# Attention stage: key tiles turned one tile ahead, prompt values and logits moved to the start of a sub-step

## What was changed

Every engine's key work (gather, turn, copy out of PSUM) is shifted two sub-steps ahead (`KLEAD = 2`), with the first key tile and the first near page taken before the loop; the logits of a key tile stay where they were. The signal that frees the near page's ring slot moves from the first logits of a sequence to the first transpose of its second key tile. On TensorE the prompt's `values` and `logits` move to the start of a sub-step, ahead of `k_turn`, `p_turn` and `turn`.

```diff
--- before.py
+++ after.py
@@ -228,6 +228,7 @@
 PLAG = 4
 VLAG = 23
 AHEAD = 6
+KLEAD = 2
 NSUB = SEQU * DB + VLAG - 4
 
 LAST = DB - 1
@@ -995,13 +996,13 @@
                                             bass.IndirectOffsetOnAxis(ap=slotidx[:, c:c + 1], axis=0)).then_inc(ring_in[r % 4], 16)
 
             pool.wait_ge(pj_ready, UPOS[("h", (3, 2))] + 1)
-            for u in range(-AHEAD, NSUB):
+            for u in range(-AHEAD - KLEAD, NSUB):
                 if u == 0:
                     pool.wait_ge(urow_ready, 1)
                     pool.dma_start(cp, urow_[0:2, :]).then_inc(ust, 16)
                     pool.dma_start(cs, urow_[2:18, :]).then_inc(ust, 16)
                     pool.wait_ge(pj_ready, len(UNITS))
-                b, x = divmod(u + AHEAD, SEQU)
+                b, x = divmod(u + AHEAD + KLEAD, SEQU)
                 if b < DB and x % 2 == 0:
                     slot_rows(b, x // 2, k_order(b, x // 2), ck, kring, kring_in, k_used)
                 b, x = divmod(u + AHEAD - VLAG, SEQU)
@@ -1296,8 +1297,10 @@
                 act.activation(PTd[:, n % 2, :], bank(3)[:, 256:512], ACT.Copy).then_inc(pd_done, 1)
 
             act.wait_ge(l_zero, 1)
+            kt_evac(0, 0)
+            near_evac(0)
             for u in range(NSUB):
-                b, x = divmod(u, SEQU)
+                b, x = divmod(u + KLEAD, SEQU)
                 if b < DB and x % 2 == 0:
                     kt_evac(b, x // 2)
                 if b < DB and x == 1:
@@ -1689,6 +1692,8 @@
                         pe.wait_ge((kt_act, kt_odd)[kk], (r, m)[kk])
                     for k in range(4):
                         i = pe.transpose(bank(4 + kk)[:, k * P:(k + 1) * P], kring[:, s, kk, k * P:(k + 1) * P], ident)
+                        if t == 1 and kk == k == 0:
+                            i.then_inc(k_used, 1)
                     i.then_inc((kt_ready, k_used)[kk], 1)
 
             def near_turn(b):
@@ -1704,9 +1709,7 @@
                 m, c = NPAGE_TILES * b + t, t % 2 * P
                 if t % 2 == 0 and m:
                     pe.wait_ge(l_done, m // 2)
-                i = pe.matmul(bank(6)[:, c:c + P], slotrow[:, t, :], MKT[:, b, :], start=True, stop=False, skip_group_check=True)
-                if t == 0:
-                    i.then_inc(k_used, 1)
+                pe.matmul(bank(6)[:, c:c + P], slotrow[:, t, :], MKT[:, b, :], start=True, stop=False, skip_group_check=True)
                 pe.wait_ge(kt_act, k_order(b, t) + 1)
                 pe.wait_ge(kt_odd, m + 1)
                 for k2 in range(2):
@@ -1858,8 +1861,15 @@
                     i = pe.transpose(bank(b)[:, k * P:k * P + w], xrow2[t][0:w, (4 * g + k) * P:(4 * g + k + 1) * P], ident[0:w, 0:w])
                 i.then_inc(x2_turned, 1)
 
+            k_turn(0, 0)
+            near_turn(0)
             for u in range(NSUB):
-                b, x = divmod(u, SEQU)
+                p, t = divmod(u - PLAG, 4)
+                if t == 0 and 2 <= p < NPR + 2:
+                    values(p - 2)
+                if 0 <= p < NPR and t in (0, 2) and t // 2 < NCHUNK[p]:
+                    logits(p, t // 2)
+                b, x = divmod(u + KLEAD, SEQU)
                 if b < DB and x % 2 == 0:
                     k_turn(b, x // 2)
                 if b < DB and x == 1:
@@ -1868,9 +1878,6 @@
                     near_p_turn(u, NEAR_AT[u])
                 if u in TURN_AT:
                     p_turn(u, *TURN_AT[u])
-                p, t = divmod(u - PLAG, 4)
-                if t == 0 and 2 <= p < NPR + 2:
-                    values(p - 2)
                 if 1 <= p <= NPR and (t % 2 == 0 or NCHUNK[p - 1] == 2):
                     turn(p - 1, t // 2, t % 2)
                 if u in FOLD:
@@ -1887,8 +1894,6 @@
                     near_logits(b)
                 if b < DB and x % 2:
                     k_logits(b, x // 2)
-                if 0 <= p < NPR and t in (0, 2) and t // 2 < NCHUNK[p]:
-                    logits(p, t // 2)
                 if u in NEARV_AT:
                     near_vals(NEARV_AT[u])
                 if u in VAL_AT:
```

## What the kernel has to compute

```python
def sparse_attend(q, k_sel, v_sel, q_pos, k_pos, rel_bias):
    logits = jnp.einsum('bthd,btkhd->bhtk', q, k_sel).astype(jnp.float32) * ATTN_SCALE
    dist = q_pos[None, :, None] - k_pos
    bias = rel_bias[t5_bucket(dist)].astype(jnp.float32)
    logits = logits + bias.transpose(0, 3, 1, 2)
    logits = jnp.where((dist >= 0)[:, None], logits, -1e30)
    p = jax.nn.softmax(logits, axis=-1).astype(v_sel.dtype)
    out = jnp.einsum('bhtk,btkhd->bthd', p, v_sel)
    return out.reshape(q.shape[0], q.shape[1], D_ATTN)
```

## Where the time went without the edit

| quantity | value |
| --- | --- |
| time before, median of 3 runs | 1788.07 us (1785.79 to 1794.21) |
| profiled execution: its own time / its span | 1791.24 us / 1789.5 us |
| TensorE busy over the span | 1688.5 us (94%) |
| VectorE, ScalarE, GpSimd busy | 841.9, 700.0, 583.1 us |
| 500 to 700 us: TensorE busy, granted clock, DMA share | 163.23 us, 0.92, 0.66 |
| 700 to 800 us: the same | 86.59 us, 0.88, 0.57 |
| 800 to 900 us: the same | 79.02 us, 0.90, 0.55 |
| 1000 to 1100 us (after the stage): the same | 100.00 us, 1.00, 0.12 |

### Profiler output for the unedited kernel

One profiled execution on the slowest core, in us unless ns is written; L12 is line 12 of the kernel. 1 busy time (PEld: TensorE's weight loads), 2 busy tenths in 40 slices (PEclk: granted clock), 3 DMA queues, 4 the chain that ended last, 5 costly groups with the idle time before them and its releaser, 6 DMA issues.

```text
span 1789.5 us, 29699 instructions
## 1 busy us (share of the span) xinstructions
PE 1688.5 (94%) x11356; PEld 1422.2 (79%) x11356; DVE 841.9 (47%) x2043; ACT 700.0 (39%) x1464; POOL 583.1 (33%) x715
## 2 busy tenths in 40 slices
PE   8999999999978788888799999999999999999998
PEld 6653554899855555555579999999999999999997
DVE  5573889996524344545465442323232323232424
ACT  4575877676145444434351231212121212211223
POOL 1100335377524565655412512222222213040400
PEclk9999999999989898989899999999999999999999
DMA  8211320146767665565560102010111111111102
GB/s 243 49 47 51 108 73 36 46 137 199 250 205 247 193 178 163 172 177 144 154 204 1 48 1 95 1 61 33 47 47 47 47 47 47 47 47 47 59 1 101
DMA packets 88619, 174.34 MB, mean 97 GB/s; under 512 B 10619, under 2 KB 38639, under 8 KB 88258
## 3 DMA queue, kind: packets, MB, share of 16 engines
q1 hardware_dynamic: 67138, 101.17, 17.3%
q0 software_dynamic: 21376, 71.75, 13.6%
HBM read 152.01 MB, written 20.88 MB: 97 GB/s over the span
## 4 chain that ended last, share of the span: by engine, by line
PE 81%; issue 7%; DVE 5%; another core or an unknown queue 3%; ACT 2%; DMA 1%; DVEq 0%; SPq 0%; ACTq 0%
PE psum L2022 7%; PE psum L2020 7%; PE psum L2009 7%; PE psum L2008 7%; PE psum L2010 7%; PE psum L2021 7%; PE psum L1691 4%; PE psum L1537 3%; PE psum L1538 3%; PE psum L1539 3%; PE psum L1830 2%; PE psum L1716 2%; PE psum L1494 2%; PE psum L1789 2%
## 5 line engine op out<-in xcount | busy, mean ns | idle before, releaser
L2008 PE MATMUL psum<-n_hi,wup_hi 128*128 128x384 f32 (+1 forms) x768 | 251.2, 327 | 0.0
L2020 PE MATMUL psum<-h_hi,wdn_hi 128*128 128x384 f32 (+1 forms) x768 | 251.2, 327 | 0.0
L2009 PE MATMUL psum<-n_lo,wup_hi 128*128 128x384 f32 (+1 forms) x768 | 251.0, 327 | 0.0
L2010 PE MATMUL psum<-n_hi,wup_lo 128*128 128x384 f32 (+1 forms) x768 | 251.0, 327 | 0.0
L2022 PE MATMUL psum<-h_hi,wdn_lo 128*128 128x384 f32 (+1 forms) x768 | 250.4, 326 | 0.0
L2021 PE MATMUL psum<-h_lo,wdn_hi 128*128 128x384 f32 (+1 forms) x768 | 250.3, 326 | 0.0
L1361 ACT ACTIVATE hrelu<-psum 128x384 f32<-128x384 f32 (+1 forms) x96 | 45.4, 473 | 503.2 <-PE psum L2010 503.2
L2670 DVE TENSOR_TENSOR h_lo<-h_full,h_hi 128x384 fp32r<-128x384 f32 (+1 forms) x96 | 112.6, 1186 | 260.6 <-ACT h_hi L1369 250.8
L2675 DVE TENSOR_TENSOR x_region<-psum,x_region 128x384 f32<-128x384 f32 (+1 forms) x192 | 102.8, 535 | 252.7 <-PE psum L2022 251.7
L1034 POOL TENSOR_TENSOR wup_lo<-wup_full,wup_hi 128x4096 fp32r<-128x4096 f32 x8 | 72.5, 9060 | 387.0 <-ACT wup_hi L1337 387.0
L994 POOL DMA_INDIRECT arena<-in_cache_v,arena x128 | 126.8, 991 | 158.1 <-PE psum L1789 116.4
(11 more groups left out here) (348 smaller groups left out, 3278.5 us busy)
## 6 DMA issues: line engine op xcount, KB each, us to landing
wup_full<-in_w_up SPq DMA_DIRECT2D x8, 2048.0 KB, 7.8
wdn_full<-in_w_down SPq DMA_DIRECT2D x8, 2048.0 KB, 7.8
arena<-k_scratch SPq DMA_DIRECT2D x32, 256.0 KB
arena<-in_x_prompt SPq DMA_DIRECT2D x14, 512.0 KB, 10.1
arena<-in_w_in SPq DMA_DIRECT2D x3, 2048.0 KB
arena<-in_w_in SPq DMA_DIRECT2D x12, 512.0 KB, 6.6
k_scratch<-arena SPq DMA_DIRECT2D x24, 256.0 KB
out<-arena SPq DMA_DIRECT2D x17, 256.0 KB, 9.0
```

What stands on the lines that cost most here:

```text
L2008: pe.matmul(b, wu_hi[:, k, col], n_hi[:, k, o:o + w], start=(k == 0), stop=False)
L2009: pe.matmul(b, wu_hi[:, k, col], n_lo[:, k, o:o + w], start=False, stop=False)
L2010: i = pe.matmul(b, wu_lo[:, k, col], n_hi[:, k, o:o + w], start=False, stop=(k == KT - 1))
L2020: pe.matmul(b, wd_hi[:, f, col], h_hi[:, hf, 0:w], start=(f == 0), stop=False)
```

## Timing with the edit

The edit cost 0.89% of the run time.

The changed kernel takes 1805.33 us (median; 1800.94 to 1811.74) against 1789.93 us for the kernel before in the same comparison: a ratio of 1.0089, 95% interval 1.0072 to 1.0107. It is slower by about 16 us where 15 us less were forecast.

A forecast was written before the change was run, and what follows sets the result against it. The prediction took TensorE's fixed order with short waits to bound the attention stage. Its terms, 6 + 6 + 2 + 4 - 3, made 15 us less: 1773 us, range 1752 to 1794.

The forecast's parts named there:

- What bounds the stage: Attention stage: TensorE sets the pace, busy about 80 to 87%, its idle time short waits in a fixed order.
- Key logits behind ScalarE's key copy: Key logits on TensorE wait 11.0 us for ScalarE's key copy; a tile of lead was to take back 6 us.
- Turn of the near page's probabilities behind VectorE: This turn waits 10.7 us while VectorE fetches prompt values; both products at the sub-step's front were to gain about 6 us.
- Turn of the prompt's probabilities behind ScalarE's copy: This turn's 7.5 us wait for ScalarE's earlier copy might lose 2 us as the softmax starts earlier.
- Equal shapes together: On TensorE some 90 shape changes fall away, roughly 0.1 us each, perhaps half real: 4 us to gain.
- Values at the head: Prompt values right behind VectorE's last probability copy: about 0.2 us lost in each of 16 two-chunk pairs, 3 us.
- The slow case named: Values opening the sub-step wait about 1 us for VectorE's copy in 16 pairs; closer lock-step gives back the rest: 1799 us.

## Review

### Why the prediction was wrong

**The main cause.** The change moved the prompt logits away from between the two halves of the probabilities' transpose. Both halves use the same PSUM bank, so the second must wait for ScalarE to copy the first out, and the logits had filled that time on TensorE. Uncovered, the hand-over costs 0.78 us even when ScalarE takes the copy at once (0.60 us of copy and 0.18 us on its two sides), and more wherever ScalarE is late. TensorE's waits at this transpose rose from 22.3 us (14.0 without a releaser, 7.5 for ScalarE, 0.8 for VectorE) to 47.1 us (15.9 and 31.2). Of these 24.8 us, 15.4 are short waits of at most 1.3 us (from 9 to 23 of them), of the size of the plain hand-over; 9.4 are waits of 2 to 7 us (from 5 to 8), in which ScalarE or something that the profile does not name is late. With the logits alone put back the kernel took 1776.25 us, against 1805.33 changed and 1789 before; with the logits left at the head, the key tile's transposes put between the halves and ScalarE's copy put ahead of its key copies it took 1784.06 us. That move on ScalarE alone kept the loss (ratio to before 1.0101), and so did the new order on TensorE without the earlier key tiles (1811.6 us).

On this the Trainium skill, "PSUM — Partial Sum Buffer", section "PSUM bank collisions raise a hardware error", says that the chip does not hold back two engines that use one bank together, and that software must guard by bank. That is why the wait cannot simply be dropped, and here the second half also writes over the first; no run here shows a collision. The Trainium skill, "Trainium Kernel Development and Optimization", section "Best Practices", says that consistent bubbles can mean that PSUM ran out. The trace agrees: the bubble recurs at the same place, 0.78 us each of the three times that a stretch of 30 us shows it for this releaser in the kernel with ScalarE's copy moved first. The stage's code uses all eight banks, and no run tried a second bank for the second half.

**What bounds the stage.** The prediction took TensorE's fixed order with its series of short waits for the limit. Right for this pair: TensorE's waits rose from 77.2 to 88.7 us in all (475 to 930 us), the stage by 10.6 us, and the busy time did not move (1688.5 to 1688.9 us over the span). It does not explain every kernel here, as the last section shows.

**Key logits behind ScalarE's key copy, 6 us to gain from turning key tiles earlier.** Right in kind, too small in size: from 12.5 us for the copy and 3.6 us without a releaser (475 to 930 us) to 2.5 us in all. But a wait taken away is not time gained: with the earlier key tiles alone the kernel took 1784.22 us, only 5 us less, and the turn of the near page's keys (7.5 us for ScalarE, 1.6 before) and the product that opens the key logits (5.5 us for VectorE, none before) waited instead.

**Turn of the near page's probabilities behind VectorE, 6 us to gain from both products at the head of the sub-step.** Right: 10.7 us became 2.5 us. Yet it is the logits at the head that buy it. With them put back it waits 10.1 us again, and that kernel is 29 us faster than the changed one all the same.

**Turn of the prompt's probabilities behind ScalarE's copy, 2 us to gain.** This is the step that failed. The prediction took the 7.5 us for a matter of when the softmax starts. It did not ask what the engine does between the first half, the copy and the second half. The wait was short because a product of 1.13 us stood there, and the diff takes that product away. The 7.5 us in 5 waits became 31.2 us in 20.

**Equal shapes together, 4 us to gain.** The prediction expected some 90 fewer changes of array shape on TensorE, at 0.1 us each of which half was real. No run isolates the gain. The 0.1 us does not come out of the two rows it was taken from, eight turns in 1.09 us and four in 0.66 us, which leave 0.23 us beside the slope; but start times in the traces bear it out. The Trainium skill, "TensorEngine Tiling (Array Packing)", section "Key Properties", says that changing the tiling mode drains TensorE, which would speak for the grouping. The trace agrees in kind: in the kernel before, eight key transposes are followed by another 128 by 128 product 0.93 us after their start and by the 128 by 64 prompt values 1.02 us after it (medians of 20 and 28); four transposes by one of their own shape after 0.44 us, by the 64 by 128 logits after 0.53 us (changed kernel, and with the logits put back). In the stage the changes fall from 368 to 292, 76 fewer, which at 0.1 us is an estimate of 7 to 8 us. TensorE's busy time there fell by only 0.8 us (351.7 to 350.9), so how much of it reached the time is open.

**Values at the head, 3 us to lose.** Their waits did grow, from 4.0 to 10.7 us. But as a change it probably helped: with the key tiles turned early and the logits in their old place, moving the values to the head took the median from 1784.22 us (1781.52 to 1787.24) to 1776.25 us (1771.01 to 1783.90). No wait pays for that: TensorE's idle time in the stage rose from 75.1 to 78.2 us, the values' own waits from 7.4 to 14.2 us, and what fell was its busy time, from 347.5 to 343.5 us.

**The slow case named.** The prediction's strongest way to slower ended at 1799 us. The time was near by luck, for it blamed the values' waits for VectorE's copy. With TensorE's order changed alone, 1811.6 us, the values waited only 5.7 us and the turn of the probabilities 31.3 us for ScalarE.

**The sum, as measured in the two traces.** These lines of the kernel before, 475 to 930 us, stand against those of the changed kernel (total us, times, longest us; L1830 is the turn of the prompt's probabilities, L1716 the key logits, L1691 the key tile's turn, L1848 the prompt values, L1749 the turn of the near page's probabilities):

```profile
PE psum L1830 <- issue: 14.0, 8, 7.0
PE psum L1716 <- ACT arena L1261: 12.5, 9, 6.0
PE psum L1691 <- issue: 11.6, 20, 1.1
...
PE psum L1848 <- issue: 4.0, 5, 1.0
PE psum L1716 <- issue: 3.6, 8, 1.0
PE psum L1749 <- issue: 3.6, 2, 1.8
```

Turn of the probabilities +24.8 us, key logits -13.6, near page's probabilities -11.8 (its 3.6 us without a releaser are gone too), values +6.7, opening product of the key logits +4.0, near page's keys +2.3, key tiles -3.1: together +9.3 us; the rest of the list adds 2.2, which makes 11.5 us beside the 10.6 us by which the stage grew. The gains came, larger than forecast; the uncovered copy took them back and more. The medians differ by 15.4 us, the profiled spans by 11.4 us, so the list explains the profiled pair rather than every microsecond of the medians.

### What to carry to other kernels

Before a piece of work is moved in an engine's program order, ask what it was covering where it stood: between two uses of one PSUM bank lies a copy by another engine (here 0.78 us with its hand-overs), and something independent has to stand there. A short wait in the profile can mean that the cover is good, not that the dependence is cheap. When a change has several parts, time each alone: here turning the key tiles earlier was a small gain (5 us), moving the values probably another, and moving the logits alone turned a kernel of 1776 us into one of 1805 us.

### What the runs showed that was not expected

The queue on ScalarE hardly mattered: putting the copy ahead of two key copies of 0.60 and 0.59 us shortened a typical wait from 0.88 to 0.78 us and did not measurably move the ratio to the kernel before (1.0089 and 1.0101).

Not every gain was a wait. The table goes from 475 us to the end of the last prompt values in each trace, in us; idle is the stretch less TensorE's busy time.

| kernel | stretch | TensorE busy | idle | granted clock |
| --- | --- | --- | --- | --- |
| before | 429.6 | 351.7 | 77.9 | 0.90 |
| changed | 440.2 | 350.9 | 89.3 | 0.90 |
| logits put back | 421.7 | 343.5 | 78.2 | 0.93 |
| logits and values put back | 422.6 | 347.5 | 75.1 | 0.92 |
| order alone, key tiles not earlier | 451.1 | 352.9 | 98.2 | 0.89 |
| probabilities turned ahead of the key tile | 421.4 | 351.6 | 69.9 | 0.92 |

The loss of the change is idle time, and covering the copy with the key tile's transposes takes it out as idle time. With the logits put back 11.1 us of the 18.5 us that come back in the stage are idle time and 7.4 us are busy time; against the kernel before its idle time is the same and its whole gain there, 7.9 us in these traces, is shorter busy time, at a granted clock of 0.93 where it was 0.90. The clock alone does not account for it, for with the probabilities turned first it was 0.92 at 351.6 us busy. What raised the clock, and how much of the busy time that saved, no run isolates.
